# Up projections of a chunk in one uninterrupted row with Silu gates, and the last output norm in two parts

**Profiler page.** The page is one execution under the profiler, slowest core; times in us unless marked ns, Lnnn a source line. Parts: engine busy times, 40 slices in busy tenths (PEclk is TensorE's granted clock), DMA queues, the critical chain, the costliest instruction groups (busy, mean ns, idle before and its releaser), DMA issues.

```text
span 2427.8 us, 37124 instructions; the slowest of 8 cores (2416.5 to 2427.8 us)
## 1 busy us (share of the span) xinstructions
PE 2202.4 (91%) x10515; PEld 1008.3 (42%) x10728; DVE 1469.1 (61%) x2386; ACT 1886.1 (78%) x3648; POOL 751.0 (31%) x586
## 2 busy tenths in 40 slices
PE   6688898999999999999988999999999989999897
PEld 2243443444444444444443444444444434444333
DVE  5455565455676578825775465655568557941674
ACT  2467898888888889886588479978898968888473
POOL 4222145320243123523145122532034222520252
PEclk9898999999999999999999999999999989999899
DMA  9775899856534564356743665454553244334342
GB/s 189 224 210 153 197 222 224 230 172 209 157 123 134 187 195 148 126 158 205 237 139 129 207 217 161 130 170 153 191 157 124 96 142 138 117 111 124 113 139 87
DMA packets 177453, 397.05 MB, mean 164 GB/s; under 512 B 20192, under 2 KB 104672, under 8 KB 177248
## 3 DMA queue, kind: packets, MB, share of 16 engines
q1 hardware_dynamic: 167888, 360.57, 47.2%
q0 software_dynamic: 9360, 34.08, 7.6%
HBM read 345.29 MB, written 78.64 MB: 175 GB/s over the span
## 4 chain that ended last, share of the span: by engine, by line
PE 52%; DVE 16%; issue 10%; ACT 9%; DMA 7%; POOL 2%; SPq 1%; DVEq 0%; another core or an unknown queue 0%; ACTq 0%; POOLq 0%
PE pb L58 52%; DVE yb L70 8%; ACT eb L61 3%; ACT yb L61 2%; DMA ob<-w_all 2%; DVE yb L67 2%; ACT a_sb L61 1%; DVE lks L64 1%; DVE x L70 1%; DMA wb<-wsl 1%; DVE ob L70 1%; POOL sq L64 1%; DMA wsl<-wb 1%; DVE hb L70 1%; DMA v_m<-vms 1%
## 5 line engine op out<-in xcount | busy, mean ns | idle before, releaser
L58 PE MATMUL pb<-hb,wsl 128*128 128x512 bf16 x3629 | 899.9, 385 | 63.7 <-DVE yb L70 35.8
L61 ACT ACTIVATE a_sb<-pb 128x512 bf16<-128x512 f32 (+2 forms) x1152 | 629.4, 579 | 174.3 <-PE pb L58 153.7
L70 DVE SCALAR_TENSOR_TENSOR yb<-pb,cf_sb,yb 128x511 f32<-128x511 f32 x704 | 525.2, 748 | 192.5 <-ACT yb L61 163.2
L64 DVE TENSOR_TENSOR lks<-lks,sp_sb 128x512 bf16<-128x512 bf16 (+2 forms) x576 | 303.2, 530 | 457.4 <-PE pb L58 434.1
L58 PEld LDWEIGHTS pb<-hb,wsl 128*128 128x128 bf16 x3712 | 354.4, 99 | 505.8 <-DVE yb L70 82.6
L58 PE MATMUL pb<-a_sb,vq 128*128 128x512 bf16 (+3 forms) x1238 | 413.9, 350 | 13.2 <-DVE ob L73 7.5
L64 POOL TENSOR_TENSOR yb<-yb 128x512 f32<-128x512 f32 x176 | 239.8, 1363 | 583.1 <-DVE yb L64 492.8
L61 ACT ACTIVATE e_sb<-pb 128x512 f32<-128x512 f32 (+2 forms) x576 | 328.4, 570 | 68.5 <-PE pb L58 66.3
L58 PE MATMUL pb<-gt,wsl 128*128 128x512 bf16 x1371 | 350.4, 381 | 26.4 <-POOL gt L64 13.7
L61 ACT ACTIVATE sp_sb<-e_sb 128x512 bf16<-128x512 f32 (+2 forms) x576 | 348.7, 605 | 29.0 <-DVE lks L64 28.5
L64 POOL TENSOR_TENSOR gt<-yb,sg 128x512 bf16<-128x512 f32 x176 | 204.0, 1159 | 180.0 <-ACT sg L61 176.9
(11 more groups left out here) (81 smaller groups left out, 2072.1 us busy)
## 6 DMA issues: line engine op xcount, KB each, us to landing
wsl<-wb SPq DMA_DIRECT2D x331, 512.0 KB, 3.8
xr<-x SPq DMA_DIRECT2D x72, 512.0 KB, 4.9
wsl<-w_all POOLq DMA_DIRECT2D x44, 512.0 KB, 10.7
wb<-wsl SPq DMA_DIRECT2D x37, 512.0 KB, 11.4
out<-x SPq DMA_DIRECT2D x32, 512.0 KB, 4.2
vq<-v_s SPq DMA_DIRECT2D x80, 192.0 KB, 3.7
vq<-v_m SPq DMA_DIRECT2D x80, 192.0 KB, 3.2
kq<-k_s SPq DMA_DIRECT2D x80, 128.0 KB, 3.2
```

The costliest lines, as they stand in the source:

```text
L58: return self.at(self.eng.matmul(*args, **kw))
L61: return self.at(self.eng.activation(**kw))
L64: return self.at(self.eng.tensor_tensor(**kw))
L70: return self.at(self.eng.scalar_tensor_tensor(**kw))
```

**Timings so far.**

| what | before |
|---|---|
| median of 3 runs | 2524.55 us (2661.06, 2524.55, 2428.73) |
| the profiled execution's own time | 2429.39 us |
| its span, slowest core (core 0) | 2427.8 us (all cores 2416.5 to 2427.8) |
| granted clock of the cores | 0.970 to 0.976 |
| PE / DVE / ACT / POOL busy | 91% / 61% / 78% / 31% |
| DMA | 397.05 MB, mean 164 GB/s |
| chain that ended last | PE 52%, DVE 16%, issue 10%, ACT 9%, DMA 7% |

**Computes.**

```python
o = concat([rmsnorm(o_sb, g_sb_out), rmsnorm(o_mla, g_mla_out)])
x = x + o @ w_out
u = rmsnorm(x, g_ffn) @ w_up                  # 1024 -> 2 * 2816
u = causal_depthwise_conv(u, conv_w, conv_b)  # width 3
gate, val = u[..., :2816], u[..., 2816:]
x = x + (silu(gate) * val) @ w_down
return rmsnorm(x, g_final)
```

**Modification.** In all eight chunks (`CALM`) the up projections and gates stand in one row, with no attention between them; `weave` emits them in one go, and then lets four parts of the attention pass before dense work goes on. The gate is one Silu on ACT and one product on POOL. With `heavy` false everywhere, both first taps are on ACT. The first half of the last chunk's output norm moves into the down projections of stage 7, two of the four output stores of chunk 6 move into stage 8, and five half-filled output projections stand between the last ticks. Stage 8 loads ACT's functions ahead with two one-column activations.

```diff
@@ -287,6 +287,8 @@
         for i in range(4):
             dn.later(lag + i, "xh", kx, i)
 
+    CALM = (0, 1, 2, 3, 4, 5, 6, 7)
+
     def up(kf):
         dn.later(0, "hfix", kf)
         for j in range(NJ):
@@ -294,9 +296,11 @@
                 dn.fill(("u", kf, j, half), 8)
                 dn.later(1, "t0", kf, j, half)
                 dn.later(2, "t12", kf, j, half)
-            for kind in ("gv", "g1", "g2", "g3"):
+            for kind in ("g3",) if kf in CALM else ("gv", "g1", "g2", "g3"):
                 dn.later(4, kind, kf, j)
             dn.later(5, "gm", kf, j)
+        if kf in CALM and kf < K - 1:
+            dn.flush(dn.q + 99)
 
     def full_stage(k):
 
@@ -511,6 +515,15 @@
                     norm_tail(("nx", kx), 0)
                     for i in range(4):
                         dn.later(4 + 3 * i, "xh", kx, i)
+                if m == 1 and not has_p:
+                    dn.later(0, "need", (k, "half"))
+                    dn.later(0, "osq", k, 0)
+                    dn.later(0, "osq", k, 1)
+                if m == 3 and not has_p:
+                    dn.fill(("no", k, 0), 4)
+                    norm_tail(("no", k, 0), 0)
+                    for i in range(4):
+                        dn.later(2 + i, "on", k, i)
                 if m == 4:
                     dn.later(1, "ysq", kf, 0)
                     dn.later(2, "ysq", kf, 1)
@@ -520,16 +533,11 @@
                 dn.flush(dn.q + 99)
                 dn.fill(("ny", kf), 8)
                 norm_tail(("ny", kf), 0)
-                for i in range(4):
+                for i in range(2):
                     dn.later(1, "yo", kf, i)
+                dn.flush(dn.q + 99)
                 dn.later(0, "need", (k, "most"))
-                for i in (0, 1, 2):
-                    dn.later(0, "osq", k, i)
-                dn.fill(("no", k, 0), 4)
-                norm_tail(("no", k, 0), 0)
-                dn.flush(dn.q + 99)
-                for i in range(4):
-                    dn.later(0, "on", k, i)
+                dn.later(0, "osq", k, 2)
         if k <= 0:
             dn.flush(dn.q + 99)
         if k == -1:
@@ -542,17 +550,17 @@
 
     def last_stage(kf):
 
-        dn.flush(dn.q + 99)
+        for m in range(5):
+            dn.quantum(("fill", ("o", kf, m), 0, 4, 8), 4)
         dn.later(0, "osq", kf, 3)
-        for m in range(3):
-            dn.quantum(("fill", ("o", kf, m), 0, 4, 8), 4)
+        for i in range(2, 4):
+            dn.later(0, "yo", kf - 1, i)
         dn.fill(("no", kf, 1), 4)
         dn.later(0, "nln", ("no", kf, 1))
         dn.later(0, "nex", ("no", kf, 1))
         for i in range(4, 8):
             dn.later(0, "on", kf, i)
-        for m in range(3, 6):
-            dn.quantum(("fill", ("o", kf, m), 0, 4, 8), 4)
+        dn.quantum(("fill", ("o", kf, 5), 0, 4, 8), 4)
         for m in range(8):
             if m < 6:
                 dn.quantum(("fill", ("o", kf, m), 4, 8, 8), 4)
@@ -596,7 +604,7 @@
     LIGHT = [ORD[k][1] == 0 for k in range(K)]
 
     def heavy(k):
-        return 0 <= k < K and ORD[k][1] >= 2
+        return 0 <= k < K and ORD[k][1] >= 2 and k - 1 not in CALM
 
     base = []
     done, over = set(), [0] * K
@@ -635,6 +643,8 @@
             over[k] += 1
             if over[k] == 8:
                 done.add(k)
+            if over[k] == 4:
+                done.add((k, "half"))
             if over[k] == 6:
                 done.add((k, "most"))
 
@@ -687,17 +697,21 @@
             ticks = [P + i for i in range(7)]
         slots = [part for u in ticks for part in tick_parts(u, u < P and LIGHT[pcs[u].k])]
         if k == K:
-            for part in slots:
+            at = 0
+            for n, part in enumerate(slots):
                 for step in part:
                     put(*step)
-            for step, _ in work:
+                if part and n > 2 and at < 5:
+                    put(*work[at][0])
+                    at += 1
+            for step, _ in work[at:]:
                 put(*step)
             continue
 
         def weave(eta, rho, sink):
 
 
-            pe, act, passed, at, ended = 0.0, 0.0, 0.0, 0, None
+            pe, act, passed, at, ended, stirred = 0.0, 0.0, 0.0, 0, None, 0
             for n, part in enumerate(slots):
                 ahead = any(step[0] == "z" and pcs[step[1]].k > k for step in part)
                 while ahead and at < len(work) and ("stored_s", k + 1) not in [step for step, _ in work[:at]]:
@@ -711,8 +725,17 @@
                     pe += cost_pe(step)
                     act += cost_act(step, k)
                     passed += cost_pe(step) + 0.5 * cost_act(step, k)
+                if stirred > 0:
+                    stirred -= 1
+                    continue
                 while at < len(work):
                     step, c = work[at]
+                    if step[0] == "hfix" and k - 1 in CALM:
+                        while work[at][0][:1] + work[at][0][1:2] != ("fill", ("d", k - 1, 0)):
+                            sink(*work[at][0])
+                            at += 1
+                        stirred = 4
+                        break
                     if c and pe + 0.5 * cost_pe(step) > max(eta * act, rho * passed):
                         break
                     if step[0] == "need" and step[1] not in done:
@@ -728,7 +751,7 @@
         nothing = lambda *step: None
         was = set(done)
         done.add(k - 1)
-        done.add((k, "most"))
+        done.update(((k, "half"), (k, "most")))
         lo_, hi_ = 0.0, 12.0
         if weave(1.0, 0.0, nothing)[0] < len(slots) - 3:
             for _ in range(24):
@@ -1530,6 +1553,9 @@
                     n = r_no[key]
                     is_taken(act, key)
                     act.activation(out=rr[n % 3][:, :], in_=rr[n % 3][:, :], func=AF.Exp, scale=-0.5).then_inc(C["rr"])
+                    if key == ("n1", K - 1):
+                        reached(act, "mmul", ("mmul", by_typ["m"][-1]["no"]))
+                        act.activation(out=ml_sb[:, 1:2], in_=ml_sb[:, 0:1], func=AF.Silu)
                 elif kind == "t0" and who(step, st) == "act":
                     _, k, j, half = step
                     b, c = ORD[k]
@@ -1549,6 +1575,8 @@
                     n = k * NJ + j
                     if n >= 2:
                         act.wait_ge(C["g3"], n - 1)
+                        if (n - 2) // NJ in CALM:
+                            act.wait_ge(C["gm"], n - 1)
                     is_taken(act, ("u", k, j, 0))
                     if ORD[k][1] > 0:
                         reached(act, "fix", ("t12", k, j, 1))
@@ -1557,6 +1585,17 @@
                     n = step[1] * NJ + step[2]
                     reached(act, "g1", ("g1", step[1], step[2]))
                     act.activation(out=eb[n % 2][:, :], in_=eb[n % 2][:, :], func=AF.Ln, bias=1.0).then_inc(C["g2"])
+                elif kind == "g3" and step[1] in CALM:
+                    _, k, j = step
+                    n = k * NJ + j
+                    if n >= 2:
+                        act.wait_ge(C["gm"], n - 1)
+                    is_taken(act, ("u", k, j, 0))
+                    if ORD[k][1] > 0:
+                        reached(act, "fix", ("t12", k, j, 1))
+                    act.activation(out=eb[n % 2][:, :], in_=yb[n % 3][:, 0, :], func=AF.Silu).then_inc(C["g3"])
+                    if j == NJ - 1 and k == K - 1:
+                        act.activation(out=ml_sb[:, 0:1], in_=ml_sb[:, 0:1], func=AF.Ln)
                 elif kind == "g3":
                     n = step[1] * NJ + step[2]
                     if n >= 2:
@@ -1905,7 +1944,10 @@
                 elif kind == "gm":
                     _, k, j = step
                     n = k * NJ + j
-                    reached(pool, "gv", ("gv", k, j))
+                    if k not in CALM:
+                        reached(pool, "gv", ("gv", k, j))
+                    else:
+                        is_taken(pool, ("u", k, j, 1))
                     if j == 0:
                         if k > 0:
                             is_full(pool, ("d", k - 1, 7))
@@ -1914,7 +1956,7 @@
                         if k + 2 < K:
                             reached(pool, "nrm", ("cn", k + 2, 4))
                     reached(pool, "g3", ("g3", k, j))
-                    tt(gt[:, j, :], yb[n % 3][:, 1, :], sb_[n % 2][:, :]).then_inc(C["gm"])
+                    tt(gt[:, j, :], yb[n % 3][:, 1, :], (eb if k in CALM else sb_)[n % 2][:, :]).then_inc(C["gm"])
 
         def sync_program(sp):
             sp.dma_start(out=craw[:, 0, :].bitcast(I32), in_=pos_d[0, 0:512].unsqueeze(0).to_broadcast([128, 512])).then_inc(k_pos0, 16)
```

**After the run.** About level: a run takes 0.27% more time than it did.

The change makes the kernel slower by 0.3%: the ratio to before is 1.0027, 95% interval 1.0018 to 1.0037. The medians of 15 runs each are 2437.04 us against 2431.41 us. The profiled execution has a span of 2432.1 us on its slowest core, against 2427.8. Some executions of either kernel put a die at a lower clock (up to 2761 us); the ratio leaves them out.

What follows compares the result with a forecast made beforehand. The prediction took TensorE to bound the kernel, busy 2202 of 2428 us. Its terms, -8 - 8 - 10 + 12 + 6 + 10 = +2 us on 2429, gave 2430 us, range 2375 to 2510.

Steps and rivals of the forecast that it cites:

- Light stages: In the light stages, where TensorE is at 71.32 of 80 us, the change should gain about 10 us together.
- The row of the last stage: In the last stage, the row without attention should take 82 us with Silu, and the stage gain 8 us.
- The last norm in two parts: In the last stage, its norm in two parts should gain some 8 us more.
- Stages 2 and 6: In these heavy stages, ACT and TensorE beside the row, both nearly full, hinder each other: about +6 us in each.
- Stages 1 and 7 beside that: In these two stages, two nearly full engines hindering each other should cost +3 us in each.
- The first row: It must take its weights from the float32 array while the DMA engines are already at a share of 1.00: +10 us.
- The strongest way to slower: Seven rows each lose 34 us of ACT; if ACT bounds the attention, four heavier stages pay some 25 us each: 2530 us.
- ACT's whole work: Over the kernel, ACT loses some 153 us: 222 us of gate activations removed, 69 us of first taps added.

**Why the prediction was nearly right in the sum and wrong in its parts.**

The forecast was no change, 2430 us against 2429 (+2 us), with faster held a little likelier than slower (0.27 against 0.26). Measured was 2437.04 us, inside the range, and a ratio of 1.0027 (1.0018 to 1.0037): a small loss, on the side that was held the less likely.

The main cause of the outcome: TensorE bounds this kernel, the change takes no matmul away, and its idle time stayed the same, 206 us a core before and 208 after. What the rows (a chunk's up projections and gates without attention between them) won in some stages was given back in others: in stage 7 by the norm in two parts, in stages 0 and 1 by the first row, and in the heavy stages 2, 3 and 6. With rows in stages 4, 5 and 8 alone, the idle time was 183 us a core. In medians of the cores, of one execution each (stages 0 to 8 end at 2421.2 us before, 2425.1 after):

- *Light stages (4 and 5, with the least attention beside them), forecast -10 us.* Measured -18.1 (stage 4 from 248.6 to 238.0, stage 5 from 276.7 to 269.2). The mechanism was right, the size too small. With rows in stages 4, 5 and 8 alone (and the norm in two parts), stages 4 and 5 gained 12.9 and 7.4 us, and the kernel took 0.9863 of the time before (0.9843 to 0.9882), some 33 us less.
- *The row of the last stage, forecast -8 us.* Measured -8.4 with the norm as before (174.7 to 166.3). That the size fits is luck: the row itself fell by 20 us, from 96.5 to 76.4, and 7.7 us of that came back behind it and 4.1 ahead of it.
- *The last norm in two parts, forecast -8 us.* This is the step that failed, and in sign. It saved 5.7 us in stage 8 and cost 18.6 in stage 7, +12.9 together. With the norm, two stores and the order of the last stage put back, all rows kept, the kernel ran at 0.9985 of the time before (0.9969 to 1.0000) against 1.0027 for the whole change. The prediction took the norm for work that moves; it did not see that a wait for half of the attention had been put into the in-order list of dense work. The down projections behind it stood still for some 30 us while ACT was full and PE at three quarters, and then ran while ACT was nearly idle. With the wait placed two down projections later, stage 7 fell from 279.0 to 270.3 us and stage 8 from 160.6 to 158.7, which is 10.6 of the 12.9 us. The loss showed only with a row in stage 7 itself: with rows in stages 4, 5 and 8 alone and the norm in two parts, stages 7 and 8 took 426.2 us, where stage 7 of before and a last stage with a row and the old norm add up to 430.7.
- *Stages 2 and 6, forecast +12 us.* Measured +6.5, and stage 3 another +2.6 that was not forecast. The cost of two nearly full engines side by side had been set at 6 us a stage and was 3.2 and 3.3.
- *Stages 1 and 7 beside that, forecast +3 each.* With the norm as before stage 7 gained 4.0 us. Stage 1's share is in the next item.
- *The first row, forecast +10 us, for weights from the float32 array.* Stages 0 and 1 took 12.4 us more, against 13 in all forecast. Two other kernels with the same first stages took 15.9 and 17.8 us more, so the close fit is in part luck. Without this row they were back at 514.0 us (512.3 before, 524.7 with it). The forecast reason, waits for weights with the DMA engines already full, holds for 8.6 us on core 0; the greater part is one gap of 13.4 us which was not forecast: a load on POOL's queue waited 15.0 us for a write-back and held the gate product behind it. That this gap is the cost is read from the waits; no run took it away alone.

The measured terms give -18.1 - 8.4 + 12.9 + 6.5 + 2.6 + 12.4 - 4.0 = +3.9 us; the ratio of the whole, 1.0027, is 6.6 us. The sum that was forecast, +2, came near by luck: an error of +21 us in the norm met errors of -8 (light stages), -7 (stage 7) and -5.5 us (stages 2 and 6).

The strongest way to slower, that rows throw away ACT's time (ACT is busy 50.0 of the 74 us of a row) and that heavy stages then pay 25 us each, did not come: they paid 3. In stage 2 ACT took that work up before and behind the row, at 90 and 93% busy. ACT's whole work fell by 107 us, not by the 153 forecast: 16 more table loads of 1.28 us (20 us) had been left out of the sum, and the attention's Exp and Ln were some 20 ns longer each (in total on core 0, Exp from 328.4 to 340.6 us, Ln from 348.7 to 360.6). The time of the kernel did not follow ACT's total either way: 107 us less work there, and no time gained.

Why the two halves of the gate's change need each other: with Silu gates spread among attention the kernel took 2646.56 us, as ACT loaded a table 317 times for 406.7 us; with rows but the Exp, Ln, Exp gate it took 2570.07 us, as six of the eight rows then take 95 to 100 us instead of 75 to 77. The waits in such a row show a chain from DVE's halo fix (a small addition for the tokens of the chunk before) over the gate to ACT's next first tap; the row of the chunk without such a fix took 75.5 us. The Trainium skill, "ScalarE: Activation LUTs", section "Table sets: the hidden batching unit", has the rule: batch activations by table set. By that rule, the trace agrees: Exp and Ln share a set (7 loads before, though both alternate all the time), and Silu does not (317 loads when it is mixed in, 23 in rows). But batching paid only in stages where TensorE had been waiting: in the light stages 4 and 5 and in the last, and not in the heavy ones.

**What to carry to other kernels.**

Work taken from the second-busiest engine is worth only the waits that it caused on the busiest: add up the bounding engine's idle time stage by stage, and make the change only in the stages that have such idle time. Here three rows, with the norm in two parts, gave 1.4%; eight gave 0.15% with the norm as before (0.9969 to 1.0000) and lost 0.27% with the norm in two parts.

A wait put into an in-order list holds all that stands behind it, also when the work it guards is tiny. Before a piece of work is moved ahead, ask what must be over by then, and what stands behind the wait; the same holds for a DMA issue that waits for a buffer on an engine that also computes.

**What the runs showed of the hardware that was not expected.**

A table load on ACT took 1283 ns each time, 317 times over, and the next activation started 20 ns behind it. Loads are the whole price of a switch here.

Write-backs of 512 KB landed in 12.4 us in the median of the kernel; one of them held POOL for 15.0 us when the DMA engines' share was 1.02. In the gap behind it, PE stood idle from 387.3 to 400.7 us (core 0), and the granted clock was at its lower level, 1.2 GHz, from 390.9 to 404.6 us. The 128x512 matmuls just behind the gap took up to 631 ns where those ahead of it took 379. The stretch of this row has a granted clock of 0.96 where the row of stage 2 has 1.00.
